# Another order of the steps of the delta rule, on all engines of one core

### Which function is being tuned?

```python
def gated_delta_chunked(q, k, v, g, beta, s0, chunk):
    ...
    a_mat = jnp.einsum('bhncd,bhnsd->bhncs', kb, k) * decay * strict
    m_mat = jnp.eye(chunk, dtype=jnp.float32) + a_mat
    rhs = jnp.concatenate([vb, kb * jnp.exp(gc)[..., None]], axis=-1)
    sol = lax.linalg.triangular_solve(m_mat, rhs, left_side=True, lower=True, unit_diagonal=True)
    u_c, w_c = sol[..., :DV], sol[..., DV:]
    att = jnp.einsum('bhncd,bhnsd->bhncs', q, k) * decay

    def step(s, xs):
        q_i, k_i, u_i, w_i, att_i, gc_i = xs
        v_new = u_i - jnp.einsum('bhck,bhkv->bhcv', w_i, s)
        o = (jnp.einsum('bhck,bhkv->bhcv', q_i * jnp.exp(gc_i)[..., None], s)
             + jnp.einsum('bhcs,bhsv->bhcv', att_i, v_new))
        g_last = gc_i[..., -1]
        s = (s * jnp.exp(g_last)[..., None, None]
             + jnp.einsum('bhck,bhcv->bhkv', k_i * jnp.exp(g_last[..., None] - gc_i)[..., None], v_new))
        return s, o
```

### Which lines change?

The string `ORDER` is replaced by another with the same letters in the same numbers. A letter stands for the next step of a stream: p and q are `prep` of the even and the odd tiles, t is `tok`, a and b are the chains of the even and the odd tiles, s is `scan`, f is `first`, g is `states`, z is `silu`, c is `cast`, h is the split of the heads' output, n is a store, and w is the split of the output weights. No step and no wait is changed. The steps of each stream keep their order among themselves.

```diff
 ORDER = (
-    "pqpqpqtapqpqpqptbqpgagaagpgbppgbgpazbpaaabpgagbabaafaqfbaabaaaabafqqabfbabfafbfqabzfbqqabzqazbtzbc"
-    "fabpzbafbabsasbaabstsappasbasbasbapppbapbabacstbaabaabsatzsabazabascabtasbasabasbsstassaacnsasswas"
-    "ssshhhwssshww"
+    "pqpqppqtptpaqppqpbgagagqbgqgabagabaagbzfbagpaaqbazabfaabazabapaabfaqfabqabapzfqbababaffbabzabpafcb"
+    "pfababafqabqsqpatazsbtabzsasbppabbapspbsapssbabcabapbabsztaabtsnbatsbaabsasbacasbassatssaaacswsass"
+    "swhhssswshhsw"
 )
```

### What did one profiled run look like?

How to read it: one execution, slowest core, us unless ns; L and a number is a source line. 1 busy time by engine, 2 the same in 40 slices (tenths; PEclk the granted TensorE clock), 3 DMA queues, 4 the chain that set the end, 5 groups by cost and what they waited for, 6 DMA issues and landing times.

```text
span 1192.7 us, 21392 instructions
## 1 busy us (share of the span) xinstructions
PE 1165.1 (98%) x9032; PEld 1134.9 (95%) x9032; DVE 783.6 (66%) x1135; ACT 508.8 (43%) x797; POOL 63.0 (5%) x48
## 2 busy tenths in 40 slices
PE   9999999999999999999998878999999999999997
PEld 9999999999999999999997667999999999999997
DVE  6887566767575743666566776537875767675764
ACT  6445333435334542433472334442443444353455
POOL 0000000000000300000014100210000000000003
PEclk9999999999999999999999999999999999999999
DMA  5422312222213322145300002322132121232212
GB/s 192 129 79 82 106 63 98 80 84 104 107 72 106 105 89 87 56 66 60 128 3 1 2 1 107 122 83 89 37 141 107 63 98 64 96 107 107 72 72 80
DMA packets 39215, 99.66 MB, mean 84 GB/s; under 512 B 12112, under 2 KB 15568, under 8 KB 39120
## 3 DMA queue, kind: packets, MB, share of 16 engines
q1 hardware_dynamic: 38064, 95.93, 24.9%
q10 hardware_dynamic: 1056, 2.36, 0.5%
HBM read 92.84 MB, written 5.44 MB: 82 GB/s over the span
## 4 chain that ended last, share of the span: by engine, by line
PE 92%; DVE 5%; issue 1%; ACT 1%; DMA 0%; DVEq 0%; POOLq 0%; POOL 0%; SPq 0%
PE ps L887 34%; PE ps L854 21%; PE ps L803 20%; PE ps L999 8%; PE ps L1408 4%; PE ps L767 1%; PE ps L1422 1%; ACT x_hi L1490 1%; DVE w_lo L2002 1%; DVE h L2064 1%; DVE d_inv L2545 0%; PE ps L969 0%; DVE S L2606 0%; PE ps L1023 0%; DVE d_t L2559 0%
## 5 line engine op out<-in xcount | busy, mean ns | idle before, releaser
L887 PE MATMUL ps<-x_hi,s_hi 128*128 128x296 f32 (+1 forms) x576 | 171.5, 298 | 0.2
L887 PE MATMUL ps<-x_hi,s_lo 128*128 128x296 f32 (+1 forms) x576 | 171.0, 297 | 0.0
L887 PE MATMUL ps<-x_lo,s_hi 128*128 128x296 f32 (+1 forms) x576 | 170.7, 296 | 0.0
L803 PE MATMUL ps<-x_hi,w_hi 128*128 128x296 f32 (+1 forms) x608 | 135.7, 304 | 0.3 <-DVE x_lo L2007 0.3
L803 PE MATMUL ps<-x_lo,w_hi 128*128 128x296 f32 (+1 forms) x608 | 132.0, 298 | 0.0
L803 PE MATMUL ps<-x_hi,w_lo 128*128 128x296 f32 (+1 forms) x608 | 131.8, 298 | 0.0
L887 PE MATMUL ps<-t_hi,s_hi 128*128 128x296 f32 (+1 forms) x432 | 128.5, 297 | 0.0
L887 PE MATMUL ps<-t_hi,s_lo 128*128 128x296 f32 (+1 forms) x432 | 128.3, 297 | 0.0
L887 PE MATMUL ps<-t_lo,s_hi 128*128 128x296 f32 (+1 forms) x432 | 128.0, 296 | 0.0
L2101 DVE TENSOR_TENSOR s_lo<-s_sum,s_hi 128x1024 fp32r<-128x1024 f32 x72 | 88.2, 1225 | 44.3 <-ACT s_hi L1477 41.6
L887 PEld LDWEIGHTS ps<-x_hi,s_hi 128*128 128x128 f32 x576 | 108.5, 188 | 0.6 <-issue 0.6
(11 more groups left out here) (335 smaller groups left out, 2469.1 us busy)
## 6 DMA issues: line engine op xcount, KB each, us to landing
raw<-weights SPq DMA_DIRECT2D x150, 512.0 KB, 3.6
raw<-weights SPq DMA_DIRECT2D x16, 384.0 KB, 3.6
S<-states SPq DMA_DIRECT2D x1, 2048.0 KB, 10.6
new_state<-S ACTq DMA_DIRECT2D x1, 2048.0 KB, 6.8
y_t<-h SPq DMA_DIRECT2D x4, 336.0 KB, 2.4
h<-x_t SPq DMA_DIRECT2D x4, 296.0 KB, 4.9
h<-x_t SPq DMA_DIRECT2D x2, 592.0 KB, 7.3
raw<-weights SPq DMA_DIRECT2D x4, 256.0 KB, 5.2
```

The lines of the kernel that those rows point to most:

```text
L803: last = nc.tensor.matmul(ps[:, slot if out is None else out, half, 0:w_half], w[:, slot, k, :], x[:, k, a:a + w_half], start=(k == 0 and ...
L887: last = nc.tensor.matmul(out, w[:, k, :], x[:, k, :], start=(start and k == 0 and r == 0), stop=(k == KT // 2 - 1 and r == 2), skip_group ...
```

### How fast was the old version?

| what | before |
|---|---|
| median of three runs | 1196.21 us (1194.6 to 1201.04) |
| the profiled execution, its own time | 1194.44 us |
| its span | 1192.7 us |
| TensorE busy (PE) | 1165.1 us, 98% |
| VectorE busy (DVE) | 783.6 us, 66% |
| ScalarE busy (ACT) | 508.8 us, 43% |
| GpSimd busy (POOL) | 63.0 us, 5% |
| chain that ended last, PE's share | 92% |
| chain that ended last, DVE's share | 5% |

### What was predicted before the run?

The prediction took TensorE to bound the kernel, idle only in the delta rule stretch. Gaps closed (minus 3 us) and opened (plus 2 us) summed to about 1 us faster: 1195 us, range 1188 to 1203 us.

### What happened to the run time?

The kernel now needs 1.2% less time.

The new order took 1183.32 us (median of 4 runs, 1181.35 to 1185.38) beside 1197.49 us for the order before (4 runs, 1194.6 to 1201.04). The ratio is 0.9881 with a 95% interval of 0.9847 to 0.9914, so the change is faster by 1.2%, about 14 us.

A forecast was written before the change was run, and what follows sets the result against it.

The forecast's parts named there:

- An order can win at most about 18 us: Delta rule stretch, 620 to 860 us: TensorE busy 222.16 of 240 us, so any order wins at most about 18 us.
- the idle time comes from round trips with VectorE: Delta rule: TensorE idles in round trips with VectorE; the largest wait is for transposes, 10.5 us in ten waits.
- Splitting the second output weights earlier: End of the stretch: splitting these weights while TensorE works on the last scan wins 1 to 2 us.
- Chains 3 and 4 out of phase: Chains of tiles 3 and 4: one's product runs under the other's transpose, perhaps winning another 1 to 2 us.
- Late exponentials of tiles 2 and 4: Exponentials right at the step needing them, behind SiLU work: they and a table load can hold VectorE, 1 us each.
- The two more table loads: ScalarE changes its table twice more, mostly hidden; a table load takes 1.28 us.
- The way to the slow side: Both chains wait for late exponentials, TensorE idles several microseconds twice, clock stays low: about 1203 us; over 0.5% slower: 0.24.
- the sum, minus 3 and plus 2 us: Whole reordered stretch: gaps closed, minus 3 us, plus gaps opened, 2 us, gives about 1 us faster, within 0.5%.

### Why the time fell, and where the prediction went wrong

The change puts the steps of the delta rule in another order. I had predicted 1195 us (1188 to 1203), about 1 us faster, with a chance of 0.27 that it is faster by over 0.5%. It took 1183.32 us against 1197.49 us (ratio 0.9881, 0.9847 to 0.9914), below the range.

**The main cause.** TensorE bounds the kernel, and the new order leaves it less idle: in the 240 us from 620 to 860 us, which hold nearly all the reordered steps, it idled 17.8 us before and 9.5 us after. The waits for transposes on VectorE went from 10.5 us in ten waits to 2.8 us in one. Over all ten orders that were run, from 3.2 us slower to 11.4 us faster at an equal granted clock, the time went with this idle time (21.4 us in the slowest, 9.5 us in the fastest).

The gain hangs on the middle of the 209 steps: with the first 62 steps in the old order and the rest new, the kernel took 1183.59 us (ratio 0.9902); with the first 143 old, 1194.93 us (1.0005). It does not follow that the new end is worth nothing behind the new middle, since the idle time fell by 4.6 us ahead of tile 2's scan (the step that carries the state through tile 2) and by 3.8 us behind it; the new middle with the old end was not run.

About 4 of the 11 us are shown to come from short transposes that no longer stand behind long VectorE steps. Putting four of those in the middle behind long steps again, in the new order, cost 3.2 to 4.3 us at an equal granted clock. Moving transposes ahead at five places of the old order (three in the middle, two behind it) took 3.4 to 4.1 us off at an equal clock, though the medians show no difference (ratio 0.9989, 0.9967 to 1.0012).

The other 7 us come from how the chain steps and the other work fit together; by what mechanism is open. The new alternation of the two chains (even tiles and odd tiles) with the old places of the rest was slower than before (ratio 1.0032), as was the reverse (1.0116). The first half of the middle alone gave 1.8 us, and the second half with the new end 4.4 us, against 10 us with all of these. In the new order tile 2's inverse goes through its levels beside tile 1's, while products of q and k of tiles 2 and 3 and the token rows of tile 2 are put off. Its end comes 9.5 us earlier (687.35 against 696.85 us), but that is not the cause by itself: with the first 109 steps old it came 1.5 us later than before, and that kernel was 4.4 us faster at an equal clock; with the new alternation alone it came 3.2 us earlier, and that kernel was slower.

**Point by point.**

- *An order can win at most about 18 us, and the idle time comes from round trips with VectorE.* Right: the order won 11 us at an equal clock, and the waits for transposes are what shrank most. The page has TensorE under nine tenths busy in four slices, the 22nd to the 25th, and in the last one, and not in six; the four are where the steps lie.
- *Splitting the second output weights earlier wins 1 to 2 us at the end.* From the first output products to the start of the next stage it took 11.8 us before and 11.5 us after: 0.3 us. TensorE idled 1.0 us there both times. I had read three VectorE pieces of the chain, 3.8 us, as time that TensorE lost. It had products of the first unit to do meanwhile, ended them at 741.79 us, and went on at 741.91 us. The chain names what released an instruction last, not how long the engine had idled before it.
- *Chains 3 and 4 out of phase win 1 to 2 us in the stretch that idled 3.3 us in 10.* Not by themselves: with everything ahead of tile 2's scan old and this part new, the kernel took 1194.93 us beside 1194.53 us, 1.5 us less at an equal clock, and a wait of 2.99 us for a transpose appeared where the new part begins. In the new order as a whole TensorE idled 3.8 us less behind that point, so the term may be right there; no run isolates it.
- *Late exponentials of tiles 2 and 4 cost 1 us each.* For tile 2 VectorE waited 0.61 us, but for a product that ended 0.1 us behind the exponentials; for tile 4 it waited 0.53 us for them. TensorE had other work at both moments, and idled 0.57 us for a masked copy soon behind the second. The two more table loads, 1.28 us each, show in no wait of TensorE. The term of 2 us was too large.
- *The way to the slow side: long waits and a low clock.* It did not come true for this order (0.91, 0.74 and 0.83 in three windows of 10 us, beside two of 0.83 before), but other orders show it. With the first 109 steps old the clock was 0.51 in 10 us, and a kernel that is 4.4 us faster at an equal clock came out 2 us faster. With the new places and the old alternation it took 1206.84 us at clocks of 0.979 to 0.987, 12 us more than before, and 9 of the 12 go with the clock.

**The step that failed** is the sum, minus 3 and plus 2 us. I priced the places that the diff makes easy to see, the end with chains 3 and 4 and the late exponentials, and gave the middle of the order, some 80 steps over 55 us with three of the ten transpose waits in it (1.77, 0.80 and 1.30 us), no term and no reason for none. The runs put 8.5 us there at an equal clock (from the 1.5 us of the new end alone to the 10 us of new middle and end), and next to nothing on the 2 us for the exponentials. The row of the waits, ten of them and 10.5 us long, asked for another way to count: to go to each wait and see what stands ahead of that transpose in the old order and in the new. Five of the ten, 6.7 us together, stood behind long steps, and undoing those five was worth 3.4 to 4.1 us at an equal clock. That count alone would have given about a third of the 11 us.

The Trainium skill, in "TensorE: Matmul & The Clock Gate", Part 1, says that the clock is either full or half and follows how busy the engine has been of late, and that how the look at activity falls against the program differs from run to run. The traces and runs here agree: in the kernel with the first 109 steps old the clock was 1.00 from 679 to 680 us and 0.50 from 681 to 682 us, and one and the same program, the order before, had mean granted clocks of 0.988 to 0.998, and times of 1200.75 to 1191.48 us with them.

### What carries over to other kernels?

Where several engines run one static order, list the waits of the bound engine one by one, and ask of each what stands ahead of the instruction it waits for; here a transpose of 0.43 us stood behind 3.9 us of other work (682.26 to 686.12 us) and held TensorE for 1.30 us. Judge an order as a whole, by the idle time of the bound engine over the whole stretch: each of its halves, spliced onto the old one, can lose, and one kind of wait can shrink (from 10.5 to 5.4 us here) while the kernel gets slower. When differences are under 1%, compare runs at the same mean granted clock too, since here 0.001 of it goes with 0.9 us, and the medians alone showed nothing of a difference of 3.4 to 4.1 us in one case.

### What did the runs show of the hardware?

- The same program spreads over 10 us (1191.0 to 1201.1 us), and the mean granted clock tells nearly all of it (0.5 us of scatter is left). In two kernels the clock fell soon behind short waits: to 0.51 in the 10 us behind waits of 0.81, 0.88 and 0.53 us, and to 0.66 in the 10 us from 700 us on, behind a wait of 2.99 us that ended at 699.24 us. But in the profiled execution of before it stayed at 1.00 from 700 to 720 us, where TensorE idled 5.8 us, so where it falls could not be foretold from the waits.
- VectorE was held by GpSimd. The multiplication L2521 (two halves, both inputs in SBUF) took 0.85 us alone; in the new order, under GpSimd's work, it took 3.07 us:

```profile
643.50 3.07 DVE L2521 TENSOR_TENSOR d_t<-d_a_t,mask 64x256 f32<-64x256 f32 x2
646.69 0.27 DVE L2531 MEMSET d_inv<- 64x256 f32 x1
646.97 1.64 DVE L2533 TENSOR_TENSOR d_inv<-mask,d_t 128x256 f32<-128x256 f32 x1
```

```profile
644.32 1.97 POOL L2786 TENSOR_TENSOR work<-d_v_new,mask 80x1024 f32<-80x1024 f32 x1
646.26 2.08 POOL L2786 TENSOR_TENSOR sq<-d_v_new,mask 80x1024 f32<-80x1024 f32 x1
```

L2521 ends at 646.57, just behind the end of the first GpSimd instruction at 646.29, and L2533 (0.42 us alone) at 648.61, behind the second at 648.34; the fill between them, which reads nothing, took 0.27 us, as it does alone. The Trainium skill, in "SBUF — State Buffer", section "Who interferes with whom", says that a VectorE instruction with two SBUF inputs and a GpSimd instruction that reads SBUF exclude each other for the whole instruction; the trace agrees. These stretched multiplications stand right ahead of the one transpose wait of 2.8 us in the new order. The order before has it too: L2533 took 2.10 us there (648.99 to 651.09 us), beside a GpSimd instruction that ended at 650.82 us, and the longest of its transpose waits, 1.77 us, followed. So part of that wait may belong to GpSimd, and the new order may still have something to win there; no run here separates the two.
